# Moving row units between stages, and an attention without TensorE's sums

## The chip, the cores and the metric

The kernel runs on one core of a Trainium2 chip. The metric is device time in microseconds (us). TensorE does the matmuls (PE in the profile, PEld its weight loads), VectorE (DVE) and ScalarE (ACT) the elementwise work, GpSimd (POOL) issues the gathers, SyncE (SP) the other transfers.

## The reference

Two transformer blocks over 512 tokens (and 16 meta tokens in the first) of width 1024, all in float32. The first: a Mamba-2 scan and a short convolution side by side, merged, and then a feed-forward layer of 16384 single-neuron experts. The second: window attention and latent attention side by side, merged, and an MLP with squared ReLU. What the change is about is the expert layer:

```python
def one(xb):
    q = (xb @ w_q).reshape(PEER_BLOCK, PEER_HEADS, 2, PEER_HALF)
    s = jnp.einsum('thjd,hjkd->thjk', q, sub_keys).astype(jnp.float32)
    sv, si = lax.top_k(s, PEER_TOPK)
    cand = sv[:, :, 0, :, None] + sv[:, :, 1, None, :]
    cs, ci = lax.top_k(cand.reshape(PEER_BLOCK, PEER_HEADS, PEER_TOPK * PEER_TOPK), PEER_TOPK)
    ...
    g = jax.nn.softmax(cs, axis=-1)
    u = expert_u[eidx]
    v = expert_v[eidx]
    act = jax.nn.gelu(jnp.einsum('td,thkd->thk', xb, u).astype(jnp.float32), approximate=False)
    return jnp.einsum('thk,thkd->td', (g * act).astype(v.dtype), v)
```

With 8 heads and a top 16 each token has 128 slots: 128 rows of `expert_u` of which a dot product is taken, and 128 rows of `expert_v` that are summed with weights.

## The kernel before

The 512 tokens are four tiles of 128, worked on in two halves of two tiles. Block one runs over half one by itself. Its experts' rows are then fetched and used in the background of later stages: half one's behind block one over half two, half two's behind block two. A helper, `Experts` (line 1125), does this.

**Row units.** A half has 512 units (`UNITS`): 128 dots of its first tile, 128 adds of its first tile, and the same of its second. A unit is one gather of 128 rows of 1024 (0.52 MB) that POOL issues (L1192) into one of 16 buffers (`RING`), and one use of it. POOL issues all gathers of a half in order, each as soon as the unit 16 before it was used. A dot is VectorE's L1266. An add is VectorE's L1276, into `h` and `u` in turn, or, for the units in `tensor_units`, four matmuls of TensorE (L1226) with a diagonal matrix of the coefficients that ScalarE makes (L1213), collected in two PSUM banks. Behind a tile's dots ScalarE takes the GELU (`bg.activate`, L1240), and VectorE multiplies the weights in (L1253). Behind its adds VectorE adds `u` to `h` (`_sum_up`, L1282) and, if TensorE had a part in the tile, the two banks (L1290).

**The plan.** Each stage may use so many units: `PLAN_ONE` for the stages of block one over half two (project, scan, merge, norm; the search of the experts takes the rest), `PLAN_TWO` for those of block two (norm, project_two, latent_heads, attend, merge_two, norm_add and so on; the MLP takes the rest). Within a stage VectorE uses units between pieces of its own work, and at its end what is left of the stage's plan (`use_rest`).

**The merge of block one** (`merge`, from line 1303). TensorE first transposes, and makes the gates (L1379, 2 MB slabs from HBM), then the short convolution's products (L1389), which VectorE multiplies (L1462) and filters. In front of this VectorE uses `BG_MERGE[0]` = 54 units, then 6, 6, 6, 4 and 4 between its pieces.

**The search** (`route`, from line 1517). Sixteen sets: TensorE makes queries (L1620) and scores (L1608), ScalarE copies them, VectorE picks the best 16 of each. Each set takes `SETS_J` = 3 units, of which those with n % 8 in (1, 3, 6) are TensorE's. Behind the sets (`PAIRS`) all 34 units that are left of the half are TensorE's.

**Block two over half one**: `project_two` (L1831 products, L1876 gates by ScalarE, latent norms by L1945 and L1971), `latent_heads`, `attend` (line 2422), `merge_two` (L2699, L2710), `norm_add` (L2778 to L2795). `attend` goes through 32 turns, one head and query tile each: scores into one of `S_BANKS` = 3 PSUM banks, softmax by VectorE and ScalarE, transposes, results into `O_BANKS` = 1 bank; `LEAD` is by how many turns the scores run ahead. Two banks hold TensorE's sums of the units in 136 to 199 of the half with n % 8 in (1, 3, 6): 24 of the stage's 86 units.

**The first MLP** (`mlp`, line 2802) works on three tiles at once: for 32 up-tiles TensorE multiplies (L2910, 16 matmuls in the trace, `UPS` = 2 banks), ScalarE takes ReLU (L2934) and square (L2936), and every four up-tiles a slab of down products follows (L2901, 48 in the trace). It starts at unit 341 of half two, so 43 dots and 128 adds of the last tile are left for it. ScalarE's GELU of this tile stands ahead of up-tile `GELU_AT` = 9:

```python
for n in range(KF):
    if bg and n == GELU_AT:
        bg.activate(act)
```

Of the kernel before, what the change touches and what calls it, by code (L numbers as in the profile page):

```python
# [28 lines left out]

PLAN_ONE = (128, 128, 150, 8)

SETS_S, SETS_Q, SETS_F, SETS_J = 5, 8, 16, 3

CHOICES = ((0, 0, 4), (0, 4, 8), (1, 0, 8))

BEFORE_EXP = (5, 12, 24)


PLAN_TWO = (20, 72, 22, 86, 48, 8, 8, 36, 24, 10, 4, 3)
TO_ATTENTION = sum(PLAN_TWO[:4])
NEG = -1.0e30

INNER = 2048
# [23 lines left out]
SLOTS = PH * TOPK  # L69
# [37 lines left out]
def _program(nc, t, out, top):  # L107
# [265 lines left out]
    bg = Experts(nc, t, sem, experts, block, ident)  # L373
    chosen_ready = sem("chosen_ready", keep=True)
    first = ExitStack()
# [106 lines left out]
    def mix_two(first, T, seen, now, plan, per, prepared=None):  # L482
# [4 lines left out]
        with ExitStack() as ctx:  # L487
# [36 lines left out]
                end_stage()  # L524
            slab = [sbuf(ctx, f"out2_slab{i}", [P, KD * SLAB]) for i in range(2)]
            landed = [sem(f"out2_landed{i}", keep=True) for i in range(2)]
            if now and first == 0:
                now.share_with_tensor(ctx, psum)
            plan()
            attend(frame, (ident, identb, hidden), small, qaT, qbT, seen, outA, outB, first, T, now, per,  # L530
                   [(s[:].rearrange("p (k n) -> p k n", k=WA // P), t[name][0], l)
# [593 lines left out]
class Experts:  # L1125
# [10 lines left out]
    IN_SCAN, IN_SEARCH = (1, 3, 6), (1, 3, 6)  # L1136
    SEARCH, PAIRS = sum(PLAN_ONE) + SETS_F, sum(PLAN_ONE) + SETS_F + 16 * SETS_J

    IN_ATTENTION = (1, 3, 6)

    def __init__(self, nc, t, sem, ctx, block, ident):
        self.block, self.ident = block, ident
        self.tables = t["peer_u"][0], t["peer_v"][0]
        self.rows = ctx.enter_context(nc.sbuf_tensor("expert_rows", [P, self.RING, D], F32, side="right"))
        self.coef = ctx.enter_context(nc.sbuf_tensor("expert_coef", [P, TT, SLOTS], F32, side="right"))
        self.landed = [sem(f"rows_landed{i}", keep=True) for i in range(self.RING)]
        self.rows_used, self.gelu_ready, self.coef_ready, self.summed, self.complete, self.pe_used, self.diag_ready = (
            sem(x, keep=True) for x in ("rows_used", "gelu_ready", "coef_ready", "experts_summed", "experts_complete",
                                        "rows_used_by_pe", "diagonal_ready"))
        self.diag = ctx.enter_context(nc.sbuf_tensor("expert_diag", [P, self.DIAGS, P], F32, side="right"))  # L1150
        self.tensor_units = [n for n in range(SLOTS, 2 * SLOTS) if n % 8 in self.IN_SCAN]
        self.tensor_units += [n for n in range(self.SEARCH, self.PAIRS) if n % 8 in self.IN_SEARCH]
        self.tensor_units += list(range(self.PAIRS, 4 * SLOTS))
        self.tensor_units += [UNITS + n for n in range(SLOTS + 8, TO_ATTENTION) if n % 8 in self.IN_ATTENTION]
        self.halves = []
        self.goal = self.done = self.active = self.diags = self.products = self.sums = self.base = 0

# [353 lines left out]
            if bg:  # L1511
                bg.use_rest(dve)

BG_MERGE = (54, 6, 6, 6, 4, 4)


def route(frame, slab_loader, ident, uT, slab, chosen, weight, room, count, bg,
# [904 lines left out]
def attend(frame, consts, small, qaT, qbT, seen, outA, outB, first, T, bg, per, ahead):  # L2422
# [6 lines left out]
    units = [("B", m, h) for m in range(T) for h in range(HB)] + [("A", m, h) for m in range(T) for h in range(HA)]  # L2429
    N, DISTANCES_AT = len(units), 3  # L2430


    S_BANKS, O_BANKS, LEAD = (3, 1, 1) if T > 1 else (4, 2, 2)

    def blocks(u):
        kind, m, _ = units[u]
# [3 lines left out]
    with ExitStack() as ctx:  # L2440
# [30 lines left out]
        @block.tensor  # L2471
        def _(pe):
            enter(pe)
            def scores(u):
                kind, m, h = units[u]
                if u >= S_BANKS:
                    pe.wait_ge(exp_done, u - S_BANKS + 1)
                ks = blocks(u)
                n = len(ks) * P
                side = slice(h % 2 * DA, h % 2 * DA + DA)  # L2480
                for part in range(len(seen)):
                    own = [k for k in ks if k // TT == part]
                    if not own:
                        continue
                    keys = slice(own[0] % TT * P, (own[-1] % TT + 1) * P)
                    o = s_bank[u % S_BANKS][:, (own[0] - ks[0]) * P:(own[-1] - ks[0] + 1) * P]
                    kaT, _, kbT, _ = seen[part]
                    if kind == "A":
                        ins = pe.matmul(o, qaT[side, h // 2, m * P:(m + 1) * P], kaT[side, h // (HA // KVA), keys],
                                        start=True, stop=True, skip_group_check=True)  # L2490
                    else:
                        pe.matmul(o, qbT[0:QB, h, m * P:(m + 1) * P], kbT[0:QB, h, keys], start=True, stop=False,
                                  skip_group_check=True)
                if kind == "A":
                    ins.then_inc(s_done, 1)
                else:

                    pe.matmul(s_bank[u % S_BANKS][:, n - P:n], hidden[:], identb[:], start=False, stop=True,
                              skip_group_check=True).then_inc(s_done, 1)

            def turn(u):
                pe.wait_ge(p_ready, u + 1)
                if u >= 2:
                    pe.wait_ge(pt_ready, u - 1)
                for i in range(len(blocks(u))):
                    ins = pe.transpose(t_bank[u % 2][:, i * P:(i + 1) * P], p_[u % 4][:, i * P:(i + 1) * P], ident[:])
                ins.then_inc(t_done, 1)

            def weigh(u):
                kind, m, h = units[u]  # L2510
                pe.wait_ge(pt_ready, u + 1)
                if u >= O_BANKS:
                    pe.wait_ge(out_done, u - O_BANKS + 1)
                ks = blocks(u)
                side = slice(h % 2 * 64, h % 2 * 64 + 64)
                for i, k in enumerate(ks):
                    _, latent, _, values = seen[k // TT]
                    v = latent[:, k % TT, h // 4 * DA:h // 4 * DA + DA] if kind == "A" else values[:, k % TT, h, :]
                    ins = pe.matmul(o_bank[u % O_BANKS][side, 0:P], v, pT[u % 2][:, i * P:(i + 1) * P],
                                    start=i == 0, stop=i == len(ks) - 1)  # L2520
                ins.then_inc(pv_done, 1)

            for u in range(LEAD):
                scores(u)
            for u in range(N + 4):
                if u + LEAD < N:
                    scores(u + LEAD)
                if 0 <= u - 2 < N:
                    turn(u - 2)
                if 0 <= u - 4 < N:  # L2530
                    weigh(u - 4)
                if bg:
                    bg.tensor_sums(pe, per * u)
            if bg:
                bg.tensor_sums(pe, UNITS)
            leave(pe)

        @block.scalar
        def _(act):
# [34 lines left out]
            for u in range(N + (5 if bg else 3)):  # L2574
                if bg:
                    bg.activate(act, per * u)
                    bg.diagonals(act, per * u)
                if bg and 0 <= u - 5 < N:
                    out(u - 5)
                if u < N:  # L2580
                    exps(u)
                if bg and 0 <= u - 1 < N:
                    norm(u - 1)
                if 0 <= u - 3 < N:
                    drain(u - 3)
            if bg:
                bg.diagonals(act, UNITS)
            leave(act)
            if bg:
                bg.activate(act)  # L2590
# [211 lines left out]
def mlp(frame, xT, slab, landed, y, T, bg, ahead, ident, eps, coming, adding):  # L2802
# [8 lines left out]
    KF = FF // P  # L2811
    W = T * P
    UPS = 2 if T > 2 else 4
    GELU_AT = 9

    order = [(False, 0)]
    for s in range(1, COUNT):
# [217 lines left out]
```

## Time and profile before

| | us |
|---|---|
| median of 3 runs | 3016.12 (2999.05 to 3029.39) |
| the profiled execution | 3004.82, its span 3003.1 |
| TensorE busy | 2377.1 |
| VectorE busy | 1749.2 |
| POOL busy | 1204.7 |
| mean granted clock of TensorE | 0.886 |

The profile is of one execution; its times count from its span's start. In the rows "L" is a line of the kernel, x the number of instructions in the group, and what stands in brackets is the idle time of the engine before and what ended it: "issue" is a wait that nothing in the profile accounts for, "remote" a semaphore whose sender isn't named. The stages of which the change speaks lie at about 1121 to 1416 (merge, block one over half two), 1452 to 1630 (search and the rest of the routing), 1700 to 1797 (project_two), 1840 to 1989 (attend), 1989 to 2070 (merge_two) and 2220 onward (first MLP).

### The profile page before, as it was taken

Reading aid. Unit: us, or ns where it says so; the run is one execution under the profiler, and the core shown is the slowest. Engines: PE = TensorE matmul, PEld = TensorE weight load, DVE = VectorE, ACT = ScalarE, POOL = GpSimd, SP = SyncE. Lnnn points to the kernel's source line nnn. Section 1 sums busy time; section 2 is a strip of 40 time slices with the busy share of each in tenths; the row PEclk is TensorE's granted clock in tenths of the full one; section 3 lists DMA queues with packets and bytes.
Section 4 is the critical chain, followed back from the end, with each engine's and each line's share of the span. In section 5 each row is a group of like instructions: output and inputs, shape, how many; then the busy total and the mean of one; then the engine's idle time right before and its main releaser. Section 6 shows DMA issues by size and latency. Waiting matters only on the chain. (4 is left out here: it accounts for less than half of the span.)

```text
span 3003.1 us, 28174 instructions
## 1 busy us (share of the span) xinstructions
PE 2377.1 (79%) x9768; PEld 1665.9 (55%) x9768; DVE 1749.2 (58%) x3622; ACT 575.1 (19%) x1560; POOL 1204.7 (40%) x1058
## 2 busy tenths in 40 slices
PE   6988899889756767998787944875787825999988
PEld 5847788565644446785553732342664302556755
DVE  3315410279998887477777769668777795000510
ACT  4411300112322220000112112311132000112321
POOL 0000000005887668476554866755656672000000
PEclk9998999999987988999898966887978957999999
DMA  3331234338999999899978998988998996242366
GB/s 145 140 126 43 91 142 146 133 126 337 414 376 338 364 358 405 328 417 414 369 277 304 341 412 292 367 327 353 415 380 332 413 411 246 102 163 104 150 240 243
DMA packets 173228, 832.05 MB, mean 277 GB/s; under 512 B 20880, under 2 KB 21136, under 8 KB 156192
## 3 DMA queue, kind: packets, MB, share of 16 engines
q0 software_dynamic: 147456, 536.94, 46.8%
q1 hardware_dynamic: 25632, 293.33, 24.8%
q8 instruction: 78, 1.28, 0.2%
q14 instruction: 62, 0.51, 0.0%
HBM read 828.09 MB, written 2.10 MB: 276 GB/s over the span
## 5 line engine op out<-in xcount | busy, mean ns | idle before, releaser
L1192 POOL DMA_INDIRECT expert_rows<-in_peer_u,chosen x512 | 659.0, 1287 | 1016.8 <-DVE chosen L1768 667.0
L1192 POOL DMA_INDIRECT expert_rows<-in_peer_v,chosen x512 | 542.3, 1059 | 278.3 <-issue 147.1
L1266 DVE SCALAR_TENSOR_TENSOR expert_rows<-expert_rows,u 128x1024 f32<-128x1024 f32 x512 | 602.3, 1222 | 63.3 <-DMA expert_rows<-in_peer_u,chosen 42.8
L2910 PE MATMUL mlp_up<-mlp_xT,mlp_slab 128*128 128x384 f32 (+1 forms) x1024 | 245.7, 397 | 110.0 <-issue 65.0
L2910 PEld LDWEIGHTS mlp_up<-mlp_xT,mlp_slab 128*128 128x128 f32 x1024 | 161.5, 198 | 197.2 <-issue 94.2
L1226 PE MATMUL expert_sum<-expert_rows,expert_diag 128*128 128x512 f32 x496 | 245.7, 643 | 30.2 <-ACT expert_diag L1213 22.3
L1276 DVE SCALAR_TENSOR_TENSOR h<-expert_rows,expert_coef,h 128x1024 f32<-128x1024 f32 x194 | 251.3, 1295 | 11.1 <-DMA expert_rows<-in_peer_v,chosen 3.7
L1276 DVE SCALAR_TENSOR_TENSOR u<-expert_rows,expert_coef,u 128x1024 f32<-128x1024 f32 x190 | 246.3, 1296 | 12.2 <-DMA expert_rows<-in_peer_v,chosen 8.5
L691 PE MATMUL product<-uT,in_slab 128*128 128x272 f32 (+1 forms) x1024 | 237.7, 388 | 8.1 <-DMA in_slab<-in_w_in 8.1
L2901 PE MATMUL mlp_down<-mlp_slab,upT 128*128 128x512 f32 x512 | 222.2, 592 | 0.0
L691 PEld LDWEIGHTS product<-uT,in_slab 128*128 128x128 f32 x1024 | 191.8, 191 | 39.6 <-issue 8.6
L1226 PEld LDWEIGHTS expert_sum<-expert_rows,expert_diag 128*128 128x128 f32 x496 | 96.6, 204 | 139.7 <-issue 139.7
L1389 PE MATMUL mix_product<-uT,mix_slab 128*128 128x258 f32 (+1 forms) x768 | 169.2, 383 | 4.6 <-DMA mix_slab<-in_w_in 4.0
L2901 PEld LDWEIGHTS mlp_down<-mlp_slab,upT 128*128 128x128 f32 x512 | 96.7, 190 | 117.1 <-issue 115.3
L1389 PEld LDWEIGHTS mix_product<-uT,mix_slab 128*128 128x128 f32 x768 | 146.8, 191 | 26.6 <-issue 5.0
L674 PE MATMUL product<-in_slab,uT 128*128 128x512 f32 x256 | 112.5, 602 | 13.9 <-DMA in_slab<-in_w_in 13.9
L2934 ACT ACTIVATE upT<-mlp_up 128x384 f32<-128x384 f32 (+1 forms) x64 | 24.6, 384 | 461.4 <-PE mlp_up L2910 268.3
L1389 PE MATMUL mix_product<-yT,mix_slab 128*128 128x256 f32 x512 | 110.9, 379 | 0.4 <-DVE u L1480 0.4
L1389 PEld LDWEIGHTS mix_product<-yT,mix_slab 128*128 128x128 f32 x512 | 97.2, 190 | 14.0 <-issue 0.8
L785 DVE SCALAR_TENSOR_TENSOR h<-h,conv_taps 128x272 f32<-128x272 f32 x96 | 48.2, 502 | 88.9 <-ACT h L759 86.6
L1831 PE MATMUL in_product<-xT,in_slab 128*128 128x256 f32 x320 | 77.5, 398 | 26.2 <-issue 25.6
L2967 DVE TENSOR_TENSOR expert_rows<-h,expert_rows 128x1024 f32<-128x1024 f32 x1 | 1.2, 1226 | 163.3 <-DMA expert_rows<-in_ln_final 163.3
(545 smaller groups left out, 3273.7 us busy)
## 6 DMA issues: line engine op xcount, KB each, us to landing
in_slab<-in_w_in SPq DMA_DIRECT2D x34, 2048.0 KB, 7.6
mix_slab<-in_w_in SPq DMA_DIRECT2D x16, 2048.0 KB, 8.2
mlp_slab<-in_w_up SPq DMA_DIRECT2D x16, 2048.0 KB, 8.3
mlp_slab<-in_w_down SPq DMA_DIRECT2D x16, 2048.0 KB, 7.7
expert_rows<-in_w_in SPq DMA_DIRECT2D x9, 2048.0 KB, 7.7
mix_slab<-in_ssd_w_out SPq DMA_DIRECT2D x8, 2048.0 KB, 8.6
out_slab<-in_w_out SPq DMA_DIRECT2D x6, 2048.0 KB, 8.3
mix_slab<-in_sc_w_out SPq DMA_DIRECT2D x4, 2048.0 KB, 8.8
```

The costliest lines, as they stand in the source:

```text
L674: ins = pe.matmul(bank[n % 4][:], uT[:, k, at:at + P], slab[s % 2][:, k, :], start=k == 0, stop=k == KD - 1)
L691: ins = pe.matmul(bank[n % 4][:, 0:W], slab[s][:, k, c:c + P], uT[:, k, A:A + W], start=k == 0, stop=k == KD - 1)
L785: ins = dve.scalar_tensor_tensor(a, b[:, k:k + W], taps[:, n, k:k + 1], a, ALU.mult, ALU.add)
L1192: pool.indirect_dma_start(out=self.row(n), out_offset=None, in_=self.tables[0 if dot else 1], in_offset=bass.IndirectOffsetOnAxis(ap=picks ...
L1226: ins = pe.matmul(self.total[side][:], self.diag[:, k % self.DIAGS, :], self.row(unit)[:, side * 512:(side + 1) * 512], start=k == self.by ...
L1266: dve.scalar_tensor_tensor(self.row(n), self.row(n), 1.0, u, ALU.mult, ALU.mult, accum_out=dot).then_inc(self.rows_used, 1)
L1276: dve.scalar_tensor_tensor(o, self.row(n), coef, o, ALU.mult, ALU.add).then_inc(self.rows_used, 1)
L1389: ins = pe.matmul(pair[r % 2][:, j, 0:w], lhs(j, k), rhs(k), start=k == 0, stop=k == k_tiles - 1)
L1831: ins = pe.matmul(both[n % 4][:, j, :], lhs(j, k), xT[:, k, :], start=k == 0, stop=k == KD - 1)
L2901: ins = pe.matmul(down[2 * m + side][:], upT[:, n % (2 * PER), m * P:(m + 1) * P], as_down(i % R)[:, j, side * 512:(side + 1) * 512], star ...
L2910: ins = pe.matmul(bank[n % UPS][:, 0:W], slab[i % R][:, k, j * P:(j + 1) * P], xT[:, k, :], start=k == 0, stop=k == KD - 1)
L2934: act.activation(o, bank[n % UPS][:, 0:W], ACT.Relu).then_inc(relu_done, 1)
```

## The change

- The merge of block one over half two takes 166 units instead of 150, all 16 more ahead of VectorE's own work (`BG_MERGE[0]` from 54 to 70). The sixteen sets of the search take 2 units each instead of 3. The sum up to `PAIRS` is 478 as before.
- Of `PLAN_TWO`, 12 units go from merge_two (48 to 36) to project_two (72 to 84).
- In block two's first attention no unit goes to TensorE; VectorE adds all of them. The two banks go to the attention: four banks for scores and two for results, and a lead of two turns, as in the attentions of one tile.
- ScalarE's GELU in the first MLP stands ahead of up-tile 8 instead of 9.

```diff
--- before.py
+++ after.py
@@ -29,17 +29,16 @@
 
 
 
-PLAN_ONE = (128, 128, 150, 8)
-
-SETS_S, SETS_Q, SETS_F, SETS_J = 5, 8, 16, 3
+PLAN_ONE = (128, 128, 166, 8)
+
+SETS_S, SETS_Q, SETS_F, SETS_J = 5, 8, 16, 2
 
 CHOICES = ((0, 0, 4), (0, 4, 8), (1, 0, 8))
 
 BEFORE_EXP = (5, 12, 24)
 
 
-PLAN_TWO = (20, 72, 22, 86, 48, 8, 8, 36, 24, 10, 4, 3)
-TO_ATTENTION = sum(PLAN_TWO[:4])
+PLAN_TWO = (20, 84, 22, 86, 36, 8, 8, 36, 24, 10, 4, 3)
 NEG = -1.0e30
 
 INNER = 2048
@@ -524,8 +523,6 @@
                 end_stage()
             slab = [sbuf(ctx, f"out2_slab{i}", [P, KD * SLAB]) for i in range(2)]
             landed = [sem(f"out2_landed{i}", keep=True) for i in range(2)]
-            if now and first == 0:
-                now.share_with_tensor(ctx, psum)
             plan()
             attend(frame, (ident, identb, hidden), small, qaT, qbT, seen, outA, outB, first, T, now, per,
                    [(s[:].rearrange("p (k n) -> p k n", k=WA // P), t[name][0], l)
@@ -1136,8 +1133,6 @@
     IN_SCAN, IN_SEARCH = (1, 3, 6), (1, 3, 6)
     SEARCH, PAIRS = sum(PLAN_ONE) + SETS_F, sum(PLAN_ONE) + SETS_F + 16 * SETS_J
 
-    IN_ATTENTION = (1, 3, 6)
-
     def __init__(self, nc, t, sem, ctx, block, ident):
         self.block, self.ident = block, ident
         self.tables = t["peer_u"][0], t["peer_v"][0]
@@ -1151,7 +1146,6 @@
         self.tensor_units = [n for n in range(SLOTS, 2 * SLOTS) if n % 8 in self.IN_SCAN]
         self.tensor_units += [n for n in range(self.SEARCH, self.PAIRS) if n % 8 in self.IN_SEARCH]
         self.tensor_units += list(range(self.PAIRS, 4 * SLOTS))
-        self.tensor_units += [UNITS + n for n in range(SLOTS + 8, TO_ATTENTION) if n % 8 in self.IN_ATTENTION]
         self.halves = []
         self.goal = self.done = self.active = self.diags = self.products = self.sums = self.base = 0
 
@@ -1511,7 +1505,7 @@
             if bg:
                 bg.use_rest(dve)
 
-BG_MERGE = (54, 6, 6, 6, 4, 4)
+BG_MERGE = (70, 6, 6, 6, 4, 4)
 
 
 def route(frame, slab_loader, ident, uT, slab, chosen, weight, room, count, bg,
@@ -2429,8 +2423,7 @@
     units = [("B", m, h) for m in range(T) for h in range(HB)] + [("A", m, h) for m in range(T) for h in range(HA)]
     N, DISTANCES_AT = len(units), 3
 
-
-    S_BANKS, O_BANKS, LEAD = (3, 1, 1) if T > 1 else (4, 2, 2)
+    S_BANKS, O_BANKS, LEAD = 4, 2, 2
 
     def blocks(u):
         kind, m, _ = units[u]
@@ -2529,10 +2522,6 @@
                     turn(u - 2)
                 if 0 <= u - 4 < N:
                     weigh(u - 4)
-                if bg:
-                    bg.tensor_sums(pe, per * u)
-            if bg:
-                bg.tensor_sums(pe, UNITS)
             leave(pe)
 
         @block.scalar
@@ -2574,7 +2563,6 @@
             for u in range(N + (5 if bg else 3)):
                 if bg:
                     bg.activate(act, per * u)
-                    bg.diagonals(act, per * u)
                 if bg and 0 <= u - 5 < N:
                     out(u - 5)
                 if u < N:
@@ -2583,8 +2571,6 @@
                     norm(u - 1)
                 if 0 <= u - 3 < N:
                     drain(u - 3)
-            if bg:
-                bg.diagonals(act, UNITS)
             leave(act)
             if bg:
                 bg.activate(act)
@@ -2811,7 +2797,7 @@
     KF = FF // P
     W = T * P
     UPS = 2 if T > 2 else 4
-    GELU_AT = 9
+    GELU_AT = 8
 
     order = [(False, 0)]
     for s in range(1, COUNT):
```

## Rows read from the trace of the kernel before

**Rows 1.** The page, its first part: busy time, share of the span, instructions.

```profile
PE 2377.1 (79%) x9768; PEld 1665.9 (55%) x9768; DVE 1749.2 (58%) x3622; ACT 575.1 (19%) x1560; POOL 1204.7 (40%) x1058
```

**Rows 2.** The page, costliest groups: busy us, mean ns, idle before and releaser.

```profile
L1266 DVE SCALAR_TENSOR_TENSOR expert_rows<-expert_rows,u 128x1024 f32<-128x1024 f32 x512 | 602.3, 1222 | 63.3 <-DMA expert_rows<-in_peer_u,chosen 42.8
...
L1276 DVE SCALAR_TENSOR_TENSOR h<-expert_rows,expert_coef,h 128x1024 f32<-128x1024 f32 x194 | 251.3, 1295 | 11.1 <-DMA expert_rows<-in_peer_v,chosen 3.7
```

**Rows 3.** Timeline of TensorE, merge front: start, us, work, [idle before <-releaser].

```profile
1159.65 14.02 PE L1379 MATMUL y_turned<-uT,mix_slab 128*128 128x256 f32 x63
...
1197.83 0.58 PE L1379 MATMUL y_turned<-uT,mix_slab 128*128 128x256 f32 x1 [1.51 <-issue]
...
1209.73 8.29 PE L1379 MATMUL y_turned<-uT,mix_slab 128*128 128x256 f32 x29 [0.82 <-issue]
```

**Rows 4.** Timelines of POOL and VectorE, merge front.

```profile
1204.70 0.94 POOL L1192 DMA_INDIRECT expert_rows<-in_peer_u,chosen  x1 [0.30 <-issue]
...
1238.94 0.70 DVE L1462 TENSOR_TENSOR sc_sx<-mix_product,sc 128x516 f32<-128x516 f32 x1 [40.31 <-PE mix_product L1389]
```

**Rows 5.** A window of the merge front: length, busy us (count) of PE, PEld, DVE, ACT, POOL, PEclk, DMA share, GB/s.

```profile
1180.00:1200.00 20.00, 9.41 (x17) 4.47 (x16) 18.00 (x30) 0.60 (x1) 15.12 (x17) 0.50 1.03 409
```

**Rows 6.** Timeline of TensorE, sets of the search.

```profile
1506.61 1.95 PE L1226 MATMUL expert_sum<-expert_rows,expert_diag 128*128 128x512 f32 x4 [0.85 <-ACT expert_diag L1213]
1508.40 3.62 PE L1620 MATMUL q_product<-uT,q_slab 128*128 128x256 f32 x16
1511.85 0.61 PE L1608 MATMUL scores<-keysT,state 128*128 128x128 f32 x4
1513.31 1.96 PE L1226 MATMUL expert_sum<-expert_rows,expert_diag 128*128 128x512 f32 x4 [0.85 <-ACT expert_diag L1213]
...
1520.02 3.67 PE L1226 MATMUL expert_sum<-expert_rows,expert_diag 128*128 128x512 f32 x8 [0.85 <-ACT expert_diag L1213]
```

**Rows 7.** Timelines of TensorE, POOL, ScalarE and VectorE, end of block two's first projection.

```profile
1772.15 14.08 PE L1831 MATMUL in_product<-xT,in_slab 128*128 128x256 f32 x64 [0.53 <-DMA in_slab<-in_w_in]
...
1789.82 0.94 POOL L1192 DMA_INDIRECT expert_rows<-in_peer_u,chosen  x1 [0.30 <-issue]
...
1793.14 0.60 ACT L1876 ACTIVATE gates<-in_product 128x512 f32<-128x512 f32 x1 [13.19 <-remote]
...
1797.66 0.18 DVE L1971 RECIPROCAL latent_scale<-latent_root 128x4 f32<-128x4 f32 x1 [16.41 <-ACT latent_root L1945]
```

**Rows 8.** Timeline of VectorE, end of the second merge, and the tile's sum.

```profile
2069.93 0.16 DVE L2790 RECIPROCAL post_mix_scale<-post_mix_root 128x1 f32<-128x1 f32 x1 [9.57 <-ACT post_mix_root L2778]
...
2086.49 1.28 DVE L1290 TENSOR_TENSOR h<-h,expert_sum 128x512 f32<-128x512 f32 x2
```

**Rows 9.** The first attention: a window of all engines, and VectorE's timeline behind the units.

```profile
1843.50:1970.50 127.00, 86.75 (x254) 40.48 (x254) 97.66 (x200) 47.24 (x163) 97.08 (x85) 0.77 0.97 359
...
1978.15 0.15 DVE L2622 COPY biased<-sink_scaled 128x1 f32<-128x1 f32 x1 [2.29 <-PE att_scores L2489]
```

**Rows 10.** Timelines of ScalarE, VectorE and POOL in the first MLP.

```profile
2352.57 0.49 ACT L2934 ACTIVATE upT<-mlp_up 128x384 f32<-128x384 f32 x1 [30.51 <-remote]
...
2355.27 0.29 DVE L1253 TENSOR_TENSOR expert_coef<-expert_coef,weight 128x128 f32<-128x128 f32 x1 [15.97 <-ACT expert_coef L1240]
...
2357.15 1.20 POOL L1192 DMA_INDIRECT expert_rows<-in_peer_v,chosen  x1 [8.36 <-DVE h L1276]
...
2499.62 0.98 POOL L1192 DMA_INDIRECT expert_rows<-in_peer_v,chosen  x1 [0.30 <-issue]
```

**Rows 11.** Timeline of TensorE in the first MLP.

```profile
2352.24 15.01 PE L2910 MATMUL mlp_up<-mlp_xT,mlp_slab 128*128 128x384 f32 x44 [0.68 <-issue]
2367.09 20.76 PE L2901 MATMUL mlp_down<-mlp_slab,upT 128*128 128x512 f32 x48
...
2473.51 0.80 PE L2910 MATMUL mlp_up<-mlp_xT,mlp_slab 128*128 128x384 f32 x1 [2.00 <-issue]
2514.74 13.60 PE L2910 MATMUL mlp_up<-mlp_xT,mlp_slab 128*128 128x384 f32 x32 [40.44 <-ACT upT L2934]
```

## The prediction

> **What bounds the kernel now.** I read the page first: engine totals [rows 1] and the cost of one row unit [rows 2]; then, for each stage that the diff touches, the timelines of the engines around the last wait. TensorE is busy 2377.1 us of 3003.1 [rows 1], so most stages end with it, and what matters is where it isn't at its pace. That is where row gathers run without a pause. In the front of the merge TensorE did 63 matmuls in 14.02 us until 1173.67; from then to 1209.73 the timeline has 25 more, single ones at 1.4 to 2.8 us from each other, the one at 1197.83 behind a wait of 1.51 us, with "issue" named as the wait; at 1209.73, five microseconds after the last gather was issued (1204.70), the 29 that were left took 8.29 us, 0.286 each [rows 3, 4]. In the window in the middle of it TensorE did 17 matmuls at a granted clock of 0.50, the lower level of 1.2 GHz, with DMA at 1.03 and 409 GB/s [rows 5]. No data was missing, and the next work of VectorE waited 40.31 us for TensorE behind it [rows 4]. So a long stream of gathers starves TensorE of instructions, and how long the stream lasts sets the time of the stage, rather than what VectorE does with the rows.
>
> **Part one, the front of the merge.** Sixteen more units go in front of VectorE's own work. VectorE's side is free: 16 dots of 1.22 us [rows 2] and a short reading of each sum are 20 to 21 us, inside the idle 40.31 [rows 4]. POOL's side is not: a gather starts every 1.24 us (0.94 of issue, 0.30 of wait, [rows 4]), so the stream ends 16 x 1.245 = 20 us later, at about 1225. By the starved pace TensorE does 7 or 8 more matmuls in it (20 / 2.8), which it saves at 0.286 later, 2 us. That is +17.5 on the path, since TensorE's products release VectorE at 1238.94 and nothing behind it has slack. Bounds: 0, if TensorE gets its instructions in spite of them, and +20. I take +17.5.
>
> **The search.** The 48 units of the sixteen sets become 32, TensorE's 18 become 12, so of the sixteen sets two with two units become sets with one and four become empty. A set with one runs in 6.70 us from sum to sum (1506.61 to 1513.31; the sets around it have the same length): the sum of four matmuls, 1.96, and queries and scores, which run from 1508.40 to 1512.46, 4.06; the rest is the wait of 0.85 for the diagonal. A set with two has 3.67 in place of 1.96 [rows 6]. Saved: 2 x 1.71 + 4 x (6.70 - 4.06) = 14.0 us. Less, if VectorE's search becomes the bound in an empty set; bounds 0 and -16 (two more waits of 0.85). I take -14. The 34 units of the tail, all TensorE's, stay where they are.
>
> **Part two, 12 units from the second merge to the projection.** In the projection the same thing happens at the end of the stream: TensorE's last product ended at 1786.23 (1772.15 + 14.08), but ScalarE, which turns it into gates, started only at 1793.14 with "remote" as the releaser; the last gather had been issued at 1789.82, and VectorE's normalisation at 1797.66 had waited 16.41 us for ScalarE [rows 7]. Twelve dots (15.4 us) fit into those 16.41. Twelve gathers lengthen the stream by 12 x 1.245 = 15 us, and the signal comes when it is over: +14. Bounds 0 and +15. In the merge the adds had ended by 2060.4 and VectorE waited 9.57 us for ScalarE behind TensorE's products until 2069.93 [rows 8]; twelve fewer adds make that wait longer and save nothing: 0, at the best -1.
>
> **Part three, the attention.** Of the 127.00 us in which it had units before, VectorE is busy 97.66 and TensorE 86.75 [rows 9]. 24 more adds of 1.295 us [rows 2] are 31.1: VectorE would be busy 128.7, more than the stretch lasts. Some of its 29 us of idle time overlap with waits that more banks remove, and TensorE gets rid of 24 x 1.96 = 47 us (four matmuls of a sum, [rows 6]), so its slack is ample. Behind the units each turn waits 2.29 us for scores [rows 9]; with the sums gone and two units of lead some 3 to 5 us of that go. I take +2 (bounds -5 and +12: the second if the 5 to 10 us of waits for rows and signals stay on top). The two adds of the TensorE banks at the end of the tile, 1.28 us [rows 8], go with nothing beside them: -1.3.
>
> **Part four, the GELU one tile earlier.** Before, the dots ended at 2339.3 (2355.27 less the wait), ScalarE ran tile 8 only at 2352.57 (a late signal, 30.51 us of "remote"), so the GELU came late and VectorE waited 15.97 us until 2355.27. POOL, its 16 buffers full, paused 8.36 us until 2357.15, and in this pause TensorE recovered: 44 matmuls in 15.01 us from 2352.24 and 48 in 20.76, before the stream, now with a backlog again, brought it down to one per 2.80 us until 2473.51; then it stood 40.44 us for ScalarE, which had its signal only when the stream was over [rows 10, 11]. The last gather was issued at 2499.62, and TensorE went on 15.1 us later, at 2514.74, at full pace to the end. After: the GELU is through at about 2341, nothing pauses, the stream and TensorE's new start come 8.2 us earlier. But the starvation that TensorE was in until 2352.24 (a wait of 0.68 on issue in that row is its end) then has no end before the stream's. TensorE gets two tiles ahead of ScalarE (two banks) and stands. What it did in the lull is still to do: half a tile (2.7), a slab of products (20.76) and tiles 12 and 13 (16 matmuls each, 15.01 / 44 x 32 = 10.9), 34.4 us. Sum 34.4 - 8.2 = +26. Bounds -14 (the whole of VectorE's earlier start, with no starvation) and +34.
>
> The Trainium skill speaks against this mechanism: "DMA: Bandwidth & Descriptors", section "Queues, rings and completion order", says that an engine takes turns between its queue rows packet by packet, so that instructions and signals would come through beside the gathers. By that rule alone parts one, two and four would be 0, 0 and -8. This trace doesn't bear it out for a stream without pauses: see the 17 matmuls in 20 us of [rows 5].
>
> **The sum.** +17.5 - 14 + 14 + 0 + 2 - 1.3 + 26 = +44.2. On the profiled execution's own time (3004.82) that is 3049; on the median of the runs (3016.12, 11 us above it) 3060. I take the middle, 3055.
>
> **Rivals.** A, as summed: 3049 to 3060 with its sizes, own range 3035 to 3082 (all upper bounds: 17.5 + 2.5 + 15 + 12 + 34 - 14 - 1.3 = +66). Chance 0.46.
> B, the MLP isn't starved further: the stream between 2347 and 2357 is no longer than others that did no harm, and TensorE recovers as it did at 2352.24. Then part four is -8 and the sum is +10: 3015 to 3026. For it: TensorE began to recover a little before POOL started again; against it: the 2.80 us apart afterwards. Chance 0.20.
> C, the other side: TensorE's instructions come through with a few more gathers, because what starves it is something of the place (the code at that point, a slab that is asked for at the same time), not the length of the stream. In the projection TensorE went through 64 matmuls in 14.08 us while POOL still issued [rows 7], which speaks for it. Then 16 and 12 dots vanish into the waits of 40.31 and 16.41 us [rows 4, 7] and the sum is 0 - 14 + 0 + 0 - 1.3 and -8 to -14, with 2 for the attention: -21 to -27 (-34 with its best bound), 2984 to 2995. It decides as soon as the first product of the merge comes by 1239. Chance 0.20.
> D, the two front streams are hidden, the MLP is starved: -14 + 2 - 1.3 + 26 = +13: 3017 to 3029. Chance 0.14.
>
> **How the numbers follow.** A difference of 1% (30 us) is about what a measurement of this kernel can tell from none. Slower by over 1%: nearly all of A, 0.43. Faster by over 1%: C at its best bounds, 0.13. Within 1%: B, D, the rest of A and C, 0.44. The time is that of A, 3055. The range goes down to C's lower part, 2992, and up to A's upper bound, 3080; it leaves out half of C and the tip of A.
>
> **What the profile would show.** Part one: POOL's last gather of the front near 1225 and the first product of L1389 near 1235 instead of 1217.86, VectorE's L1462 near 1256 (C: at 1239). The search: twelve sets at 6.70 us, four near 4.1, and its stage 14 us shorter. Projection: ScalarE's last gates near 1807, that is 14 us behind part one's and the search's balance (C: no shift). Attention: VectorE without idle time, its stretch within 129 us, steps of under 3.5 us behind the units. MLP: GELU right behind the last dot, no pause of POOL, TensorE at one matmul per 2.8 us from 2347 on (B: 48 matmuls in a row soon after). I am wrong if TensorE keeps its pace next to the lengthened streams, or if the GELU, which now comes ahead of tile 8's drain, holds up TensorE by itself.

## The result: 0.85% slower

The changed kernel took 3040.86 us in the median of 24 runs (3024.53 to 3061.83), the kernel before 3015.25 in 24 (2993.21 to 3039.36): a ratio of 1.0085, 95% interval 1.0062 to 1.0108, or +25.6 us. The forecast was 3055, its range 2992 to 3080; the result also lies in the own range of case A. The profiled execution of the changed kernel took 3046.7 us (span 3044.9), 42 us more than that of before, against a sum of +44.2. Single executions scatter by as much as that (24 of the kernel before took 2993 to 3039 us), and the stage table below shows in which stages.

**The front of the merge.** TensorE's, POOL's and VectorE's timelines, in the order of [rows 3, 4]; the columns are start, us, work, and idle time with its releaser.

```profile
1210.00 0.58 PE L1373 MATMUL y_turned<-uT,mix_slab 128*128 128x256 f32 x1 [2.22 <-issue]
...
1218.43 14.22 PE L1373 MATMUL y_turned<-uT,mix_slab 128*128 128x256 f32 x55 [0.81 <-issue]
1232.49 7.78 PE L1383 MATMUL mix_product<-uT,mix_slab 128*128 128x258 f32 x35
...
1230.28 0.94 POOL L1186 DMA_INDIRECT expert_rows<-in_peer_u,chosen  x1 [0.30 <-issue]
1258.29 1.68 POOL L1186 DMA_INDIRECT expert_rows<-in_peer_u,chosen  x1 [27.07 <-DVE expert_rows L1260]
...
1253.57 0.70 DVE L1456 TENSOR_TENSOR sc_sx<-mix_product,sc 128x516 f32<-128x516 f32 x1 [30.61 <-PE mix_product L1383]
```

TensorE's own work is still what VectorE waits for: VectorE's wait shrank from 40.31 to 30.61 us, and yet its first product work starts at 1253.57 in place of 1238.94. TensorE was at single matmuls, up to 2.8 us apart, until 1218.43 instead of 1209.73, and had 55 left instead of 29. The time is the forecast one, but the way to it isn't: the last gather was issued 25.6 us later than before (1230.28 against 1204.70), not 20, and TensorE was back at its pace 12 us ahead of it, where before it came back 5 us behind the last gather. So the end of the gathers isn't what ended the slow stretch here.

**The search.** TensorE's timeline; between the two sums lie the queries and scores of two sets, one of them without a unit (compare [rows 6]).

```profile
1513.14 1.95 PE L1220 MATMUL expert_sum<-expert_rows,expert_diag 128*128 128x512 f32 x4 [0.85 <-ACT expert_diag L1207]
1514.93 0.61 PE L1602 MATMUL scores<-keysT,state 128*128 128x128 f32 x4
1515.38 7.07 PE L1614 MATMUL q_product<-uT,q_slab 128*128 128x256 f32 x32
1522.29 0.61 PE L1602 MATMUL scores<-keysT,state 128*128 128x128 f32 x4
1523.75 1.96 PE L1220 MATMUL expert_sum<-expert_rows,expert_diag 128*128 128x512 f32 x4 [0.85 <-ACT expert_diag L1207]
```

The two sets took 10.61 us from sum to sum instead of 2 x 6.70: 2.8 us saved for an empty set (2.64 in the prediction).

**The projection.** TensorE's, POOL's, ScalarE's and VectorE's timelines, as in [rows 7].

```profile
1768.06 14.08 PE L1825 MATMUL in_product<-xT,in_slab 128*128 128x256 f32 x64 [0.82 <-DMA in_slab<-in_w_in]
...
1802.79 0.94 POOL L1186 DMA_INDIRECT expert_rows<-in_peer_u,chosen  x1 [0.30 <-issue]
...
1808.17 0.60 ACT L1870 ACTIVATE gates<-in_product 128x512 f32<-128x512 f32 x1 [31.12 <-remote]
...
1812.69 0.18 DVE L1965 RECIPROCAL latent_scale<-latent_root 128x4 f32<-128x4 f32 x1 [15.97 <-ACT latent_root L1939]
```

TensorE's last product ended at 1782.14, four microseconds earlier than before; ScalarE went on 26 us later, when the gathers, whose last one was issued at 1802.79, had run out. Before, it was 7 us. VectorE goes on 15.0 us later than before, although the block began 1 us earlier.

**The attention.** A window that opens 5.5 us ahead of the attention's first turn and ends 2 us behind its last unit, with the columns of [rows 9], and VectorE's timeline at its end.

```profile
1852.00:1994.00 142.00, 62.88 (x180) 33.44 (x180) 132.08 (x229) 40.98 (x144) 108.33 (x96) 0.50 0.97 366
...
1994.14 0.13 DVE L2608 COPY biased<-sink_scaled 128x1 f32<-128x1 f32 x1
...
1997.04 0.17 DVE L2622 RECIPROCAL att_inv<-att_sum 128x1 f32<-128x1 f32 x1 [1.56 <-ACT probs L2541]
```

VectorE is busy 132.08 of the 142 us, and the steps behind the units follow each other in 1.1 us, where before each took 3.5, with a wait of 2.29 for TensorE in it. TensorE, with less to do, is at a granted clock of 0.50 (1.2 GHz) in this window, 0.77 in that of before. From the first turn to the end of the last unit it took 134.5 us instead of 127.0, more than the 129 that were forecast.

**The MLP.** ScalarE's, TensorE's and POOL's timelines, as in [rows 10, 11].

```profile
2353.45 0.31 ACT L1234 ACTIVATE expert_coef<-expert_coef 128x128 f32<-128x128 f32 x1 [17.27 <-issue]
2502.27 0.49 ACT L2920 ACTIVATE upT<-mlp_up 128x384 f32<-128x384 f32 x1 [148.51 <-issue]
...
2371.72 0.80 PE L2896 MATMUL mlp_up<-mlp_xT,mlp_slab 128*128 128x384 f32 x1 [1.79 <-issue]
...
2458.52 0.80 PE L2896 MATMUL mlp_up<-mlp_xT,mlp_slab 128*128 128x384 f32 x1 [2.00 <-issue]
2502.81 6.96 PE L2896 MATMUL mlp_up<-mlp_xT,mlp_slab 128*128 128x384 f32 x16 [43.50 <-issue]
2521.54 7.83 PE L2896 MATMUL mlp_up<-mlp_xT,mlp_slab 128*128 128x384 f32 x16 [11.77 <-ACT upT L2920]
2529.21 20.76 PE L2887 MATMUL mlp_down<-mlp_slab,upT 128*128 128x512 f32 x48
...
2504.01 0.98 POOL L1186 DMA_INDIRECT expert_rows<-in_peer_v,chosen  x1 [0.30 <-issue]
```

The GELU is over at 2353.8, right behind the last dot, and POOL doesn't pause. TensorE goes from 2371.72 to 2458.52 at one matmul per 2.80 us, 32 of them, two tiles; then it stands. ScalarE takes the first of the two tiles only at 2502.27, 88 us after its last matmul. The slab of 48 products, started before at 2367.09 in the lull, starts at 2529.21.

### The profile page after: what moved, and what is told of

Read it like the earlier page. It is cut to its first block and busy times, and to the rows that moved or that the text cites. A ratio compares the mean times of both kernels' runs of the same rounds, so it can differ in the third digit from the quotient of the medians.

```text
span 3044.9 us, 27899 instructions
## 1 busy us (share of the span) xinstructions
PE 2340.8 (77%) x9648; PEld 1654.8 (54%) x9648; DVE 1786.9 (59%) x3650; ACT 566.1 (19%) x1530; POOL 1204.2 (40%) x1058
## 5 line engine op out<-in xcount | busy, mean ns | idle before, releaser
L1270 DVE SCALAR_TENSOR_TENSOR h<-expert_rows,expert_coef,h 128x1024 f32<-128x1024 f32 x209 | 268.5, 1285 | 7.4 <-DMA expert_rows<-in_peer_v,chosen 3.4
L1270 DVE SCALAR_TENSOR_TENSOR u<-expert_rows,expert_coef,u 128x1024 f32<-128x1024 f32 x205 | 263.5, 1285 | 9.9 <-DMA expert_rows<-in_peer_v,chosen 7.8
L688 PE MATMUL product<-uT,in_slab 128*128 128x272 f32 (+1 forms) x1024 | 238.0, 388 | 8.5 <-DMA in_slab<-in_w_in 8.5
L1220 PE MATMUL expert_sum<-expert_rows,expert_diag 128*128 128x512 f32 x376 | 178.2, 625 | 23.6 <-ACT expert_diag L1207 15.7
L1220 PEld LDWEIGHTS expert_sum<-expert_rows,expert_diag 128*128 128x128 f32 x376 | 72.8, 201 | 106.7 <-issue 101.7
L2499 PE MATMUL att_turned<-ident,probs 128*128 128x128 f32 x136 | 38.1, 379 | 81.1 <-ACT probsT L2549 47.7
```

The costliest lines, as they stand in the source:

```text
L688: ins = pe.matmul(bank[n % 4][:, 0:W], slab[s][:, k, c:c + P], uT[:, k, A:A + W], start=k == 0, stop=k == KD - 1)
L1220: ins = pe.matmul(self.total[side][:], self.diag[:, k % self.DIAGS, :], self.row(unit)[:, side * 512:(side + 1) * 512], start=k == self.by ...
L1270: dve.scalar_tensor_tensor(o, self.row(n), coef, o, ALU.mult, ALU.add).then_inc(self.rows_used, 1)
```

## The stages over all executions

Each run of the study left a profile. These are the times between the starts of fixed VectorE instructions (lines of the kernel before; "third L1034" is the third instruction of that line in the run), worked out from the timelines. "With" are the executions whose kernel has the part; what stands behind a colon is the mean.

| stage | without | with | difference | the sum had |
|---|---|---|---|---|
| merge, third L1034 to fifth L1507 | 264.0, 264.4, 274.9, 277.7, 285.4, 290.9: 276.2 | 288.1, 288.8, 289.6, 295.6: 290.5 | +14.3 | +17.5 |
| search and tail, fifth L1507 to third L1290 | 236.2 to 239.2, six: 238.0 | 216.9 to 219.5, five: 218.1 | -19.9 | -14 |
| projection, first L2138 to L1971 | 156.9 to 162.5, eight: 159.4 | 166.2, 174.0, 176.2: 172.1 | +12.7 | +14 |
| heads and attention, to the first L2723 | 195.9 to 199.4, eight: 197.6 | 193.4, 194.0, 199.3: 195.6 | -2.0 | +2 |
| merge_two and sum, to the last L2138 | 93.6 to 94.2, seven: 93.8 | 92.4, 93.4: 92.9 | -0.9 | -1.3 |
| MLP, fifth L2723 to L2967 | 448.5, 455.1, 455.3, 455.7: 453.7 | 473.6, 485.2: 479.4 | +25.7 | +26 |

They add up to +29.9, beside +25.6 between the medians. The merge of the same code took 264 to 291 us. (The executions with a depth of 6, below, aren't in the table; those with a paced MLP are, up to the MLP, but for the merge of the kernel whose merge is paced too.)

The merge is a mixture of two cases. The table shows its front, from the third L1034 to the fifth L1462, VectorE's first product; "starved" is an execution in which TensorE was down to single matmuls for 28 us or more; in the others it was 7 us at most.

| front of the merge | 54 units | 70 units |
|---|---|---|
| TensorE starved | 119.1, 121.9, 128.9, 132.4: 125.6 | 133.0, 136.8: 134.9 |
| TensorE not starved | 94.1, 96.9: 95.5 | 125.7, 127.4: 126.6 |

Where TensorE is starved, 16 more units cost 9 us; where it isn't, 31 us, since then VectorE's 70 dots are what the product waits for. The mean over all is +15. Which case an execution falls into isn't settled by the units, as both occur with both. The two quick ones with 54 units, and one of those with 70, have the paced MLP (below); with one profile of each kernel it isn't shown whether that has a part.

## Experiments

**Part one alone.**

```diff
-PLAN_ONE = (128, 128, 150, 8)
+PLAN_ONE = (128, 128, 166, 8)
-SETS_S, SETS_Q, SETS_F, SETS_J = 5, 8, 16, 3
+SETS_S, SETS_Q, SETS_F, SETS_J = 5, 8, 16, 2
-BG_MERGE = (54, 6, 6, 6, 4, 4)
+BG_MERGE = (70, 6, 6, 6, 4, 4)
```

> Only part one: 16 more units in front of the merge (BG_MERGE[0] 70, PLAN_ONE 166) and two units per search set instead of three. Starvation theory: the merge's first product for VectorE comes 15 to 17 us later, the search gives 14 back, the run is +1 to +4 us (ratio 1.000 to 1.001). If TensorE gets its instructions beside the gathers, the first product comes at its old time and the run is 14 us faster (0.995).

Measured: 3012.04 against 3026.36, ratio 0.9955 (0.9928 to 0.9982). By the ratio that is what the rival had said, and not the +1 to +4 us that I had expected. The profile says otherwise of the way there: the search gave 21 us (216.9 against a mean of 238.0), and the merge took 288.1, 12 more than the mean of the kernels with 54 units. In this execution TensorE wasn't starved, and VectorE's 70 dots were what the first product waited for (timelines of TensorE and VectorE):

```profile
1197.92 28.00 PE L1389 MATMUL mix_product<-uT,mix_slab 128*128 128x258 f32 x128
1248.36 8.91 PE L1389 MATMUL mix_product<-uT,mix_slab 128*128 128x256 f32 x32 [22.44 <-DVE sc_sx L1462]
...
1247.52 0.69 DVE L1462 TENSOR_TENSOR sc_sx<-mix_product,sc 128x516 f32<-128x516 f32 x1
```

So the 16 units cost time either way, as a longer starvation or as dots on the path, and by the table of the fronts more in the second way. By the stage means part one is worth +14.3 - 19.9 = -5.6, by the run's ratio -14 (-22 to -5); I had given it +3.5, which the interval excludes.

**Part two alone.**

```diff
-PLAN_TWO = (20, 72, 22, 86, 48, 8, 8, 36, 24, 10, 4, 3)
+PLAN_TWO = (20, 84, 22, 86, 36, 8, 8, 36, 24, 10, 4, 3)
```

> Only part two: 12 units from the second merge to the projection. Starvation theory: ScalarE's last gates come 14 to 15 us later and the second merge gives nothing back, +10 to +15 us (1.003 to 1.005). If the twelve dots vanish into VectorE's wait of 16 us: 0.

Measured: 3039.43 against 3026.36, ratio 1.0051 (1.0020 to 1.0083), +15 us, as the starvation theory had it. The second merge gives back less than 1 us. The profiled execution bears the theory out only in part: the projection took 166.2 us, 7 more than the mean without, and ScalarE's last gates came 5 us before the last gather was issued, not behind it.

**Part four alone.**

```diff
-    GELU_AT = 9
+    GELU_AT = 8
```

> Only part four: the GELU ahead of up-tile 8. Starvation theory: POOL no longer pauses, TensorE stays at one matmul per 2.8 us until the gathers end, +20 to +30 us in an execution like the profiled one (1.007 to 1.010). If POOL's pause only cost time: 8 to 14 us faster (0.995 to 0.997).

Measured: 3040.92 against 3026.36, ratio 1.0049 (1.0015 to 1.0083), +15 us, below the 20 to 30 that I had expected, which the interval (5 to 25 us) takes in at its upper end; in its profiled execution the MLP took 473.6, 20 us more than the mean without. In ScalarE's timeline TensorE's signals come late while the gathers run: the first of the tiles below was complete at 2350.95, and ScalarE took it at 2437.37.

```profile
2342.18 0.31 ACT L1240 ACTIVATE expert_coef<-expert_coef 128x128 f32<-128x128 f32 x1 [14.82 <-issue]
2437.37 0.49 ACT L2934 ACTIVATE upT<-mlp_up 128x384 f32<-128x384 f32 x1 [94.89 <-issue]
...
2482.11 0.49 ACT L2934 ACTIVATE upT<-mlp_up 128x384 f32<-128x384 f32 x1 [43.69 <-issue]
...
2511.62 0.49 ACT L2934 ACTIVATE upT<-mlp_up 128x384 f32<-128x384 f32 x1 [28.46 <-remote]
```

**Part three alone**, with all that belongs to it in `attend` and its caller.

```diff
-        self.tensor_units += [UNITS + n for n in range(SLOTS + 8, TO_ATTENTION) if n % 8 in self.IN_ATTENTION]
...
-    S_BANKS, O_BANKS, LEAD = (3, 1, 1) if T > 1 else (4, 2, 2)
+    S_BANKS, O_BANKS, LEAD = 4, 2, 2
```

> Only part three: no TensorE sums in the first attention, 4 score banks, 2 result banks, lead 2. By the trace of after: the attention 3 us shorter and the tile's sum 1.3 shorter: -4 us (0.999). If more adds on VectorE cost: +5 to +12 (1.002 to 1.004).

Measured: 3030.25 against 3026.36, ratio 1.0000 (0.9979 to 1.0020). Nothing that can be measured.

The four ratios add up to +0.55%, the change measured +0.85% (0.62 to 1.08); with intervals of some 0.3% each that is no contradiction.

**Depth.** Is it the number of gathers that stand issued? POOL lets out a gather only when the unit six before it has been used.

```diff
-                before = n - self.RING
-                if before in self.tensor_units:
+                for before in (n - self.RING, n - 6):
+                    if before in self.tensor_units:
...
```

> The kernel before, with POOL's gathers let out at most 6 ahead of their use (16 buffers stay). If the starvation of TensorE comes from many gathers standing issued and not landed, it vanishes: merge front some 15 us, projection some 15 us, MLP 80 to 115 us shorter, in all 3 to 5% faster (0.95 to 0.97). If it comes from the saturated bandwidth alone, nothing changes, or it is up to 1% slower where VectorE now waits for rows.

Measured: 3067.46 against 3032.82, ratio 1.0124 (1.0072 to 1.0176); neither theory had that. The starvation is gone: the MLP took 368.0 us instead of 455.1, and no stretch of single matmuls is left in it. But a unit now takes longer: 1.8 us in the MLP (232 us for the 128 adds, 1.28 each before), and what VectorE waits for is rows. Groups of the stretch 2560 to 2740 of this kernel (line, work, x count, busy and mean ns, idle before):

```profile
L1192 POOL DMA_INDIRECT expert_rows<-in_peer_v,chosen x98 | 108.8, 1111 | 72.8 <-DVE h L1276 27.9 <-issue 27.6 <-DVE u L1276 17.4
...
L1276 DVE SCALAR_TENSOR_TENSOR h<-expert_rows,expert_coef,h 128x1024 f32<-128x1024 f32 x50 | 64.2, 1285 | 35.6 <-DMA expert_rows<-in_peer_v,chosen 32.4 <-issue 2.4 <-DVE u L1276 0.5
```

Against the execution of before, the MLP gains 87 us, and what follows L2967 another 24. More is lost elsewhere: 45 up to the scan, 44 in the scan, 29 in the rest of the merge, 24 in the T = 1 tile of block two, and some 25 in smaller pieces.

**Pace.** The depth stays 16, and in the first MLP POOL lets out three of the last 128 gathers whenever TensorE begins a new quarter of a slab.

```diff
+                k = n - 2 * UNITS + SLOTS
+                if k >= 0:
+                    pool.wait_ge(self.paced, PACE_FROM + k // PACE)
...
+                                if coming and m == 0 and side == 0:
+                                    ins.then_inc(bg.paced, 1)
...
+                            if coming and k == 0:
+                                ins.then_inc(bg.paced, 1)
```

`PACE_FROM` is 8 and `PACE` 3; the first increment is on the first down product of a quarter, the second on the first up matmul of an up-tile.

> The kernel before, with the 128 gathers of the last tile's adds let out three at each quarter slab that TensorE begins in the first MLP (about 1.7 us per gather instead of 1.28). Starvation theory: TensorE keeps its pace, the MLP ends about 115 us earlier: 0.96. If TensorE's stall from 2389 to 2514 had another cause (ScalarE, slabs), the gathers come later and the run is 0 to 1% slower.

Measured: 2896.81 against 3032.82, ratio 0.9581 (0.9538 to 0.9623). TensorE's timeline and windows of this kernel (columns as in [rows 5]):

```profile
2397.40 20.76 PE L2906 MATMUL mlp_down<-mlp_slab,upT 128*128 128x512 f32 x48
...
2380.00:2400.00 20.00, 20.00 (x62) 11.41 (x61) 15.08 (x13) 4.06 (x8) 12.62 (x13) 1.00 1.02 415
2400.00:2420.00 20.00, 20.00 (x50) 9.16 (x49) 15.17 (x13) 0.00 (x0) 12.77 (x13) 1.00 1.02 415
```

TensorE is busy in all of both windows at full clock, and the MLP takes 330.8 us, 123 fewer than the mean without pacing, while the DMA engines are as full as ever. Some 13 us of the 136 lie elsewhere; the profiled execution has one of the two quick merges (264.0). The queues in the stretch 2400 to 2470 (packets, MB, share of 16 engines) show what differs; first the kernel before:

```profile
q0 software_dynamic: 7863, 28.63, 102.6%
q14 instruction: 2, 0.02, 0.1%
```

then the paced one:

```profile
q0 software_dynamic: 5683, 20.70, 73.9%
q1 hardware_dynamic: 576, 8.39, 28.1%
```

So a full DMA share doesn't by itself starve TensorE. It is tempting to say that a share which the gathers' queue has to itself does, but the traces don't bear that out. That no slabs move may be a consequence, as TensorE asks for none while it stands; and in the projection the same queue had the engines to itself while TensorE kept its full pace. This is the stretch 1768 to 1782 of the changed kernel, its window (columns as in [rows 5]) and its queue:

```profile
1768.00:1782.00 14.00, 13.94 (x64) 12.08 (x64) 12.93 (x21) 0.60 (x1) 10.65 (x12) 1.00 1.03 410
...
q0 software_dynamic: 1575, 5.74, 102.7%
```

The reverse is there too. In the kernel before, slabs (queue q1) had 72.7% of the engines from 1202 to 1208, and TensorE still did only two matmuls:

```profile
1202.00:1208.00 6.00, 1.17 (x2) 0.86 (x3) 0.00 (x0) 0.00 (x0) 2.81 (x3) 0.50 1.02 431
...
q1 hardware_dynamic: 114, 1.87, 72.7%
```

What the experiments show is that pacing the gathers, or a depth of 6, ends the starvation; which property of the stream brings it on they leave open, and also whether the tie to TensorE's progress matters or a slower rate of gathers alone would do.

**Part one with a depth of 6**: the edits of both together.

> Part one with the depth of 6. If depth is the cause: the gain of part one's search (20 us by the stages) on top of e5, with no loss in the merge front: 20 us faster than e5_depth6. Else as e1_merge (0.9955).

Measured: 3071.21, ratio 1.0141 (1.0109 to 1.0173), no gain on the 1.0124 of the depth alone. I had expected 20 us. The search gave most of them (226.4 us for search and tail, 244.0 with the depth alone), and the front of the merge took them back: its first product came 135.6 us after the stage's start instead of 113.3, with no wait of VectorE ahead of it, so its dots are the bound there.

**The changed kernel with a depth of 6**: the depth's edit on top of the whole change.

> The changed kernel with the depth of 6. If depth is the cause, all of the change's losses go (projection 0, GELU 0 or a gain of up to 8) and it is 20 to 30 us faster than e5_depth6. Else it stays at 1.0085 of before.

Measured: 3086.81, ratio 1.0193 (1.0157 to 1.0229), 19 us worse than the depth alone where I had expected 20 to 30 better. Front 138.8 against 113.3, projection 177.7 against 157.4. VectorE waits for nobody ahead of the next work in either stage, so each moved unit costs 1.4 to 1.7 us (22 and 25 us for 16, 20 for 12).

**Part one, paced**: part one's edit and the pace's.

> Part one together with the pacing of e6 (0.9581 alone). If the two add up (part one alone 0.9955): 0.953 to 0.954, 13 us faster than e6_paced.

Measured: 2885.49 against 3029.19, ratio 0.9528 (0.9494 to 0.9561): they add up.

**The changed kernel, paced**: the pace's edit on top of the whole change.

> The changed kernel with the pacing of e6. Starvation theory: the GELU's loss in the MLP (24 us by the stages) goes with the starvation, the projection's (11 us) stays, so 0.956 to 0.959, some 10 us slower than e9_merge_paced. If the GELU's loss isn't starvation: 30 us or more slower than e9_merge_paced (0.963 or more).

Measured: 2898.34, ratio 0.9570 (0.9527 to 0.9613), 13 us slower than part one paced; the intervals overlap. Its MLP took 331.1 us, against 332.0: the GELU's loss is gone, and the projection's is there (176.2 against 158.4).

**Part one, with the merge's front paced too** (three gathers at every group of eight k of the gates' matmuls, for 54 gathers; the first matmul of each group raises `front`, not shown here).

```diff
+                k = n - sum(PLAN_ONE[:2]) - self.RING
+                if 0 <= k < 54:
+                    pool.wait_ge(self.front, min(k // 3 + 1, 16))
```

> As e9_merge_paced, and in the front of the merge POOL lets out three gathers at every 16 matmuls that TensorE records. If the front's starvation can be broken in the same way, the first product comes some 95 us after the stage's start (126 and 137 us in the two executions with 70 units) and the run is 10 to 25 us faster than e9_merge_paced. If VectorE's 70 dots are the bound by then (70 x 1.53 us of pace = 107 us), 0 to 10 us faster.

Measured: 2888.87, ratio 0.9523 (0.9485 to 0.9560), the same as without. The first product came after 127.6 us, not after 107, with no wait of VectorE ahead of it: the dots are the bound, as in the second expectation, but at a slower pace than I had given them.

**Part four, paced**: `GELU_AT` 8 and the pace's edit.

> Only part four with the pacing of e6. Starvation theory: the MLP is TensorE's at full pace and the run equals e6_paced within 8 us (0.956 to 0.960). If the early GELU costs by holding up ScalarE ahead of up-tile 8 itself: 10 us or more slower (0.962 or more).

Measured: 2892.15, ratio 0.9572 (0.9516 to 0.9627), beside 0.9581 for the pace alone; the MLP took 334.9. With the gathers paced, the place of the GELU makes no difference that can be measured, which fits a loss through POOL's missing pause and not through ScalarE.

## Why the prediction was right, and where its sizes were off

**Merge front, +17.5.** The size was met, +14.3 over ten executions, and that is in part luck. My working had TensorE's recovery tied to the end of the gathers, 20 us later, with 7 or 8 matmuls more done in the meantime. In the changed kernel it recovered 12 us before the last gather, 8.7 us later than before, with 26 matmuls fewer done; the two errors cancel. Among the executions in which TensorE was starved, 16 units cost 9 us, and where it wasn't, 31, with VectorE's dots as the bound, a case that I didn't have. My case C took the wait of 40.31 us as free room for the dots; it is room only as long as starvation makes it (without it the first product comes at 94 to 97 us with 54 units).

**Search, -14.** Of the terms taken by stages the one that was mis-sized most: -19.9. From the first scores to the last the trace gives 113.8 and 101.8 us, 12 less. The rest is in the tail, which I had called untouched: from its last scores to the end of TensorE's sums 73.8 us before, 67.2 now. Before, TensorE idled 4.15 us there for a diagonal and POOL 5.58 us for a buffer; what shortened these waits I did not test apart.

**Projection, +14.** Measured +12.7 by stages and +15 alone. In the changed kernel the signal is the thing that is late, as predicted, not TensorE's work; in the profiled execution of part two alone the signal came 5 us before the last gather, and the stage lost 7 us. (The twelve dots that I set against the wait are 14.7 us by the mean of [rows 2], not 15.4; nothing hangs on it.)

**Merge_two 0 and the sum -1.3**: -0.9 together in the two executions with both; parts two and three alone show 93.7 each, beside 93.8 without. So the -1.3 isn't shown.

**Attention, +2.** Measured -2.0 by stages and nothing alone, and the single executions (193.4, 194.0, 199.3) lie on both sides of the mean without, 197.6. The working was off in a way that cancels: from the first turn to the last L2636 the three executions with the part took 139.2 to 143.7 us, a mean of 8 more than without, in spite of the shorter steps. The wait behind it, for TensorE's first product of merge_two, went from a mean of 18.8 to 9.5. What shortened that wait wasn't tested; with a depth of 6 it is 9.4 without the part too.

**MLP, +26.** +25.7 by stages, +15 (5 to 25) alone, and +1.5 where the gathers are paced (333.0 in two executions, 331.5 in three). The explanation by TensorE's lull holds: the loss is there only with the starvation.

**The skill's rule** on queues is that each DMA engine takes turns between the queues with work, packet by packet (the Trainium skill, "DMA: Bandwidth & Descriptors", section "Queues, rings and completion order"). The runs bear it out for slabs beside gathers: in the paced MLP they share the engines 28 to 74 and TensorE keeps its pace. That instructions and signals would therefore come through beside the gathers was my own inference, and it failed in the MLP and held for the 64 matmuls of the projection. Which path is blocked (the fetching of instructions, the semaphores' writes) is open: the profile calls it "issue" and "remote", and no run separates the two.

**The forecast time** was 14 us too high. The sum of +44.2 was 18.6 above the +25.6 measured: 10 of that is the search and the attention, 4 the merge and the projection, and 4 the stage means don't account for. By the parts alone the gap is wider: they come to about +16 us (-14, +15, 0 and +15), so part one was put 17 us too high and part four 11. That the time still fell well inside a range of 88 us says little for the single sizes. (Its lower end, 2992, lies near the top of case C's 2984 to 2995, so it left out more than half of C.) The base, the middle between the profiled execution and the median, was 5 us below the median of 24 runs and made up for a part.

## What to carry over

When gathers run in the background, look for stretches where TensorE issues single matmuls at fixed distances with "issue" as the wait: there a wait of VectorE for TensorE isn't free room for more units. Ask also what the units would cost without the starvation, where VectorE's own dots can be the bound. Tie the rate of the gathers to the progress of the engine that they would starve, by a semaphore of that engine: this alone was worth 4.2%, with part one 4.7%, where moving units by hand moved less than 1%. A depth of 6 did it too, but slowed the gathers in stages where nobody was starved, and the kernel with it; depths between 6 and 16 weren't tried.

## What the runs showed of the hardware

- Beside a gather queue at 102.6% of the DMA engines TensorE did one matmul per 2.80 us in the MLP of the kernel before (2400 to 2470). In the changed kernel its signals reached ScalarE 88 us late in the MLP and 26 us late in the projection. With the gathers paced, and 28.1% of the same total taken by slabs, TensorE kept its pace.
- The share alone doesn't decide it: beside a gather queue at 102.7% TensorE did 64 matmuls in 14.08 us in the projection, and with slabs at 72.7% (1202 to 1208 of the kernel before) it did two matmuls in 6 us.
- With a depth of 6 a unit of 0.52 MB takes 1.8 us instead of 1.28 in the MLP.
- The same merge of the same code took 264 us in the two executions in which TensorE wasn't starved and 275 to 291 in the four in which it was; in the MLP the starvation paused for 35 us around a pause of 8 us in the gathers [rows 10, 11].
- TensorE's granted clock was 0.50 in the attention when its sums were taken away (busy 62.88 of 142.00 us); the run with that part alone was no slower (1.0000).
